# Order of loads and place of the modulation tiles in the first feed-forward block of a hybrid decoder step

## The chip, the cores and the metric

The kernel runs on one core of one Trainium2 chip. Its measure is the device time of one execution in microseconds. Below, TensorE is PE in the profile, VectorE is DVE, ScalarE is ACT, GpSimd is POOL and SyncE is SP.

## The reference

One layer of a decoder for 256 prompt tokens and 8 x 4 sample tokens, 288 in all, of width D = 1024. Only its first part matters here:

```
h = x + 1/2 * g1 * SwiGLU_1(RMSNorm(x) * (1 + sc1) + sh1)
h = h + g2 * W_out[ GDN(hn) ++ MoBA(hn) ],  hn = RMSNorm(h) * (1 + sc2) + sh2
h = h + 1/2 * g3 * SwiGLU_2(RMSNorm(h) * (1 + sc3) + sh3)
(sh, sc, g) x 3 = SiLU(c) @ w_ada + b_ada        # w_ada: 1024 x 9216

def swiglu(x, w_up, w_down):
    gate, up = jnp.split(x @ w_up, 2, axis=-1)   # w_up: 1024 x 5632
    return (jax.nn.silu(gate) * up) @ w_down     # w_down: 2816 x 1024
```

All of it is float32. c has 9 rows: one for the prompt, eight for the samples. A final norm and the caches follow.

## The kernel before, in words

Everything is written out by hand for each engine, with semaphores between them; no scheduler moves anything. Activations lie transposed, features on the 128 partitions, in eight chunks of 128 features by 288 tokens (`h`, `xs`, `hn`). Weights come in tiles of 2 MB into a ring of four slots, `wring`. SP loads them in the order of the list `tiles`, two transfers of 1 MB a tile, and a slot is loaded again when its last reader has signalled (`released`, `load`).

- **Modulation tiles.** w_ada is cut into 18 tiles of 512 columns. `ada_mm(j)` is the product of tile j with SiLU(c) (32 matmuls, line 787), ScalarE copies it out (`ada_copy`, L1467), `ada_T(j)` turns it (line 768), and VectorE adds the bias (`mod_tile`, L1711). Tiles 0 and 1 are the shift of the first norm, tiles 2 and 3 its scale, tiles 4 and 5 its gate.
- **First norm.** `prompt_features` turns x on TensorE, VectorE copies it to `h`, GpSimd squares it, `sumsq` adds the squares with a matmul (L852), ScalarE makes the inverse norm by logarithm and exponential. Then VectorE makes the coefficients (L1726), scales each chunk (`scaled`, L1741) and does five steps for the sample tokens at once for all chunks (L1729 to L1759); ScalarE adds the shift and rounds (`hnR`), and VectorE makes the rest of the rounding (`rest`, L1745). Eight spare matmuls (L941, L942) stand on TensorE ahead of the first up tile.
- **Split products.** Each weight and each activation is split into a rounded part and a rest, and a product is three matmuls (`split_products`, L805 to L807). ScalarE rounds a weight tile in four quarters of two chunks (`round_quarters`, L1434) and VectorE subtracts (`rest_quarters`, L1719).
- **Up tiles.** Tile j gives two hidden chunks, s = 0 and 1, each with a gate and an up bank: 96 matmuls. `up_tile` goes through the chunks of features bank by bank; `first_up_tile` has the chunk outermost, so that it can start on the first chunk alone. ScalarE takes the silu of the gate bank (`gate_silu`) and VectorE multiplies, rounds and subtracts (`hidden`, L1773 to L1781).
- **The loop.** Five turns of two up tiles. TensorE does an up tile, then the transpose of one modulation tile, then the product of the next. VectorE does the even hidden chunk, the rests of quarters 0 and 1 of the next up tile, the odd hidden chunk, the rests of quarters 2 and 3, and then `mod_tile`.
- **Down tiles.** Two halves of the output by three tiles of hidden chunks, 96, 96 and 72 matmuls. Then the second norm and the other two sublayers, which the diff leaves alone.

Of the kernel before, what the change touches and what calls it, by code (L numbers as in the profile page):

```python
# [20 lines left out]
P = 128  # L21
# [37 lines left out]
ADA_TILES = NMOD * D // 512  # L59

# [67 lines left out]
def build_program(nc, a, o):  # L128
    lay, _, cwidth = const_layout()
    with ExitStack() as ctx:  # L130
# [291 lines left out]
        s_wo = [sem(f"s_wout{i}_landed") for i in range(2)]  # L422
# [79 lines left out]
        def halves(t, slot, j=None):  # L502
# [5 lines left out]
            if t[0] == "ada":  # L508
                j = t[1] if j is None else j
                return [(w[:, 4 * k:4 * k + 4, :], wada[:, 4 * k:4 * k + 4, bass.ds(j * 512, 512)]) for k in range(2)]  # L510
# [103 lines left out]
        def _(sp):  # L614
# [8 lines left out]

            load(0)
            load(1)
            sp.wait_ge(s_x, 32)
            for n in range(2, LOOP + 4):
                load(n)
            sp.dma_start(const[:, lay["tri"][0]:cwidth], a["consts"][:, lay["tri"][0]:cwidth]).then_inc(s_cst2, 16)
            with sp.Fori(1, 5) as i:  # L630
                for k in range(4):
# [5 lines left out]
                    else:  # L637
                        j = i * 2 + 6 + k // 2
# [16 lines left out]
            for g in (1, 0):  # L655
                sp.wait_ge(s_PV, 32 - 2 * g)
                for k in range(2):
                    sp.dma_start(wo[g][:, 4 * k:4 * k + 4, :], wout[:, 4 * k:4 * k + 4, 512 * g:512 * g + 512]).then_inc(s_wo[g], 16)
# [14 lines left out]
        def _(pool):  # L673
            pool.dma_start(xin[:, 0:2, :], a["x_prompt"][0].rearrange("(t p) d -> p t d", p=P)).then_inc(s_x, 16)
            pool.dma_start(xin[0:NS, 2, :], a["x_sample"].rearrange("b t d -> (b t) d")).then_inc(s_x, 16)
# [88 lines left out]
        def _(pe):  # L764
# [71 lines left out]
            def normed(ni, k):  # L836

                if k == 0:
                    pe.wait_ge(s_hs, ni + 1)
# [20 lines left out]
            def down(l):  # L860
                for g in range(2):
                    for t in range(3):
# [4 lines left out]
                        pe.wait_ge(s_hid, FC * l + 8 * t + n)  # L867
                        for i in range(4):
                            if l == 0 and g == 0 and t == 0 and i == 3:
                                pe.wait_ge(s_modr, 16)  # L870
# [15 lines left out]
                        if t < 2:  # L886
                            m.then_inc(s_dpart, 1)

# [38 lines left out]

            pe.wait_ge(s_cT, 1)
            ada_mm(0, *tile(("ada", 0)))
            prompt_features()  # L930
# [24 lines left out]
            ada_T(15, 1)  # L955
            pe.wait_ge(s_modr, 15)
# [410 lines left out]
            for g in range(2):  # L1367
                pe.wait_ge(s_wo[g], 32)
# [30 lines left out]
        def _(act):  # L1399
# [20 lines left out]
            def round_quarters(u, qs, i=0, step=0):  # L1420

                t, n = split[u], number[split[u]]
                if 0 in qs:
                    act.wait_ge(s_w[n % RING], i * (8 * step * (1 + (u < S1ST))) + 32 * (n // RING + 1))
# [7 lines left out]
                for q in qs:  # L1432
                    c = quarter(t, q)
# [12 lines left out]
            def norm(ni):  # L1446
# [3 lines left out]
                if ni < 3:  # L1450
                    sh = modT[:, 3 * ni * KD:(3 * ni + 1) * KD, :]
                    for c in range(KD):
                        if ni == 0 and c % 2 == 0:
# [9 lines left out]
            def ada_copy(j, odd):  # L1463
# [768 lines left out]
```

## Time and profile before

| what | us |
|---|---|
| three runs: lowest, median, highest | 893.29, 896.58, 897.94 |
| profiled execution: span (the page gives no other time of it) | 896.0 |
| TensorE busy | 831.4 (93%) |
| VectorE busy | 497.5 (56%) |
| ScalarE busy | 311.2 (35%) |
| GpSimd busy | 118.1 (13%) |
| read from HBM | 199.47 MB, 228 GB/s over the span |

A page counts an engine's busy time over its span; the chain of work that ended last gives 83% of the span to TensorE. Times of rows count from the span's first instruction. "Idle before" is how long the engine stood still ahead of an instruction, with the engine and line that released it. Two matmuls overlap in the pipeline, so that one lasts 0.29 us while the next starts 0.13 us after it. PEclk is the granted clock of TensorE, 1.00 for its upper level.

### The profile page before, as it was taken

The page shows a single profiled execution, that of the slowest core. Times are in us where ns is not written, and L with a number is a line of the kernel's source. Part 1 is how long each engine was busy: PE and PEld are TensorE (multiplying, and loading weights), DVE is VectorE, ACT ScalarE, POOL GpSimd, SP SyncE. Part 2 cuts the span into 40 slices and gives each one's busy share as a digit, 9 for nine tenths or more (in the row PEclk, how much of TensorE's full clock was granted, in tenths as well). Part 3 has the DMA queues.
Part 4 walks back from the last instruction along what each step waited for, and adds up shares of the span by engine and source line. Part 5 has one row for each costly group of instructions (what it writes and reads, how often), then busy time and mean ns, then how long its engine had stood idle before and what let it go on. Part 6 is the DMA issues. An engine that isn't in the chain of part 4 may idle for free.

```text
span 896.0 us, 21613 instructions
## 1 busy us (share of the span) xinstructions
PE 831.4 (93%) x8513; PEld 743.6 (83%) x8513; DVE 497.5 (56%) x936; ACT 311.2 (35%) x562; POOL 118.1 (13%) x209
## 2 busy tenths in 40 slices
PE   3889999999999899989999677998999999999996
PEld 2689999998999899986666554765769999999996
DVE  0363545455155576936788895475457545553363
ACT  1242433333133435466556323000235433442321
POOL 1100000000021000043333232230230000000021
PEclk9999999999999999999999798999999999999998
DMA  9989897878345393257999898797682445543401
GB/s 309 368 277 381 274 310 250 308 249 316 116 165 188 125 346 101 95 204 264 332 354 337 263 346 280 277 363 263 205 276 95 150 136 186 187 147 113 163 1 53
DMA packets 122461, 205.44 MB, mean 229 GB/s; under 512 B 7580, under 2 KB 57142, under 8 KB 122258
## 3 DMA queue, kind: packets, MB, share of 16 engines
q1 hardware_dynamic: 109424, 165.64, 53.9%
q0 software_dynamic: 11648, 38.45, 12.5%
q8 instruction: 54, 0.88, 0.4%
q10 hardware_dynamic: 1314, 0.30, 0.2%
q14 instruction: 21, 0.17, 0.1%
HBM read 199.47 MB, written 4.88 MB: 228 GB/s over the span
## 4 chain that ended last, share of the span: by engine, by line
PE 83%; DVE 8%; DMA 3%; SPq 2%; ACT 2%; issue 1%; POOL 0%; DVEq 0%; POOLq 0%; ACTq 0%
PE bank L805 19%; PE bank L807 19%; PE bank L806 19%; PE bank L768 5%; PE bank L1374 3%; PE bank L787 3%; PE bank L1168 2%; DVE wring_rounded L1719 2%; DMA wring<-in_w_ada 1%; PE bank L1321 1%; PE bank L1317 1%; PE bank L1087 1%; DVE kv L1933 1%; PE bank L1104 1%; DMA kv<-in_cache_v 1%
## 5 line engine op out<-in xcount | busy, mean ns | idle before, releaser
L805 PE MATMUL bank<-hn_rounded,kv_rounded 128*128 128x288 f32 x928 | 277.0, 298 | 7.4 <-DVE wring_rounded L1719 5.5
L806 PE MATMUL bank<-xs_rounded,kv_rounded 128*128 128x288 f32 x928 | 274.4, 296 | 0.0
L807 PE MATMUL bank<-hn_rounded,wring_rounded 128*128 128x288 f32 x928 | 273.7, 295 | 0.0
L1719 DVE TENSOR_TENSOR wring_rounded<-wring,kv_rounded 128x1024 fp32r<-128x1024 f32 (+1 forms) x164 | 188.1, 1197 | 77.1 <-ACT kv_rounded L1434 77.0
L1434 ACT CAST kv_rounded<-wring 128x1024 fp32r<-128x1024 f32 (+1 forms) x164 | 158.4, 1024 | 176.1 <-PE bank L807 123.4
L805 PEld LDWEIGHTS bank<-hn_rounded,kv_rounded 128*128 128x128 f32 x928 | 174.6, 188 | 12.3 <-DVE wring_rounded L1719 7.5
L807 PEld LDWEIGHTS bank<-hn_rounded,wring_rounded 128*128 128x128 f32 x928 | 175.3, 189 | 0.0
L806 PEld LDWEIGHTS bank<-xs_rounded,kv_rounded 128*128 128x128 f32 x928 | 174.8, 188 | 0.0
L805 PE MATMUL bank<-region_rounded,kv_rounded 128*128 128x288 f32 x352 | 105.2, 299 | 1.3 <-DVE modT L1711 1.3
L806 PE MATMUL bank<-region_rounded,kv_rounded 128*128 128x288 f32 x352 | 104.5, 297 | 0.0
L807 PE MATMUL bank<-region_rounded,wring_rounded 128*128 128x288 f32 x352 | 104.2, 296 | 0.0
L1773 DVE TENSOR_TENSOR sgate<-sgate,bank 128x288 f32<-128x288 f32 x44 | 20.0, 455 | 131.1 <-PE bank L807 123.2
L689 POOL TENSOR_TENSOR xs<-h 128x288 f32<-128x288 f32 x21 | 14.0, 666 | 484.5 <-DVE h L1797 484.2
L805 PEld LDWEIGHTS bank<-region_rounded,kv_rounded 128*128 128x128 f32 x352 | 66.7, 189 | 1.5 <-DVE modT L1711 1.5
L807 PEld LDWEIGHTS bank<-region_rounded,wring_rounded 128*128 128x128 f32 x352 | 66.9, 190 | 0.0
L806 PEld LDWEIGHTS bank<-region_rounded,kv_rounded 128*128 128x128 f32 x352 | 66.8, 190 | 0.0
L1401 ACT ACTIVATE sgate<-bank 128x288 f32<-128x288 f32 x44 | 18.1, 411 | 103.6 <-PE bank L807 103.6
L568 POOL DMA_DIRECT2D kv<-in_cache_v x64 | 34.3, 537 | 85.8 <-issue 48.7
L787 PE MATMUL bank<-wring,cT 128*32 128x128 f32 x1152 | 37.5, 287 | 7.3 <-DMA wring<-in_w_ada 7.3
L1601 ACT COPY wring<-bank 128x512 f32<-128x512 f32 x64 | 33.7, 593 | 23.9 <-PE bank L768 23.9
L787 PEld LDWEIGHTS bank<-wring,cT 128*32 128x32 f32 x1152 | 32.9, 116 | 10.5 <-issue 10.1
L1168 PE MATMUL bank<-kv,const 128*32 128x512 f32 x256 | 32.8, 624 | 6.7 <-DMA kv<-in_cache_v 4.9
(317 smaller groups left out, 988.4 us busy)
## 6 DMA issues: line engine op xcount, KB each, us to landing
wring<-in_ffn_up SPq DMA_DIRECT2D x44, 1024.0 KB, 7.7
wring<-in_w_ada SPq DMA_DIRECT2D x36, 1024.0 KB, 10.9
wring<-in_ffn_down SPq DMA_DIRECT2D x16, 1024.0 KB, 7.4
kv<-in_cache_v SPq DMA_DIRECT2D x64, 256.0 KB, 5.0
kv<-in_cache_v POOLq DMA_DIRECT2D x64, 256.0 KB, 5.1
wring<-in_w_in SPq DMA_DIRECT2D x14, 1024.0 KB, 7.9
kv<-in_cache_k SPq DMA_DIRECT2D x44, 256.0 KB, 5.0
kv<-in_cache_k POOLq DMA_DIRECT2D x44, 256.0 KB, 5.3
```

What stands on the lines that cost most here:

```text
L568: eng.dma_start(dst, cache[which][bass.ds(p, 1), :, :].rearrange("a p n -> (a p) n")).then_inc(landed, 16)
L768: return nc.tensor.transpose(out, in_, ident[0:n, 0:n])
L787: m = nc.tensor.matmul(out[32 * g:32 * g + 32, 0:P], cT[:, k, :], wring[:, slot, k, g * P:(g + 1) * P], start=(k == 0), stop=(k == KD - 1) ...
L805: nc.tensor.matmul(out, hi, rhs_hi, start=start, stop=False)
L806: nc.tensor.matmul(out, hi, rhs_lo, start=False, stop=False)
L807: return nc.tensor.matmul(out, lo, rhs_hi, start=False, stop=stop)
L1168: m = mm(ps[7][32 * b4:32 * b4 + 32, :], pT[:, n % 2, y, 32 * b4:32 * b4 + 32], v_page(q, b4), start=(blk == 0 and y == 0), stop=False, ti ...
L1374: m = mm(ps[4 * (1 - g) + i][:, 0:TOK], wo[g][:, k, i * P:(i + 1) * P], mix[:, k, :], start=(k == 4), stop=(k == 3))
L1434: nc.scalar.copy(whiR[:, u % 2, c, :], wring[:, n % RING, c, :]).then_inc(s_whi, 1)
L1601: nc.scalar.copy(ktb[:, c % 2, pair, :], ps[(2 * w + pair) % 3][:, :]).then_inc(s_ktA, 1)
L1719: v.tensor_tensor(wringR[:, slot, c, :], wring[:, slot, c, :], whiR[:, u % 2, c, :], ALU.subtract).then_inc(s_wlo, 1)
L1773: v.tensor_tensor(both, both, ps[2 * odd + 1][:, 0:TOK], ALU.mult).then_inc(s_hm, 1)
```

## The change

- **Loads.** x is loaded by SP, ahead of the modulation tiles, and no longer by GpSimd; SP doesn't wait for it any more. The first up tile comes in two halves of four chunks: the first behind modulation tiles 0 and 1, the second behind 2 and 3. The order of the list is now three modulation tiles, up tile 0, a modulation tile, then up and modulation tiles in turn; tiles 14 and 15 stand among the down tiles.
- **Which modulation tile is which.** By `FIRST_MODS`, the first two loaded are the shift and the scale of chunks 0 to 3, the next two those of chunks 4 to 7.
- **First norm.** VectorE does coefficients, sample steps and scaling for chunks 0 to 3 when two modulation tiles are there, and again for chunks 4 to 7. `first_up_tile` has the products of tile 2 ahead of chunk 2, the transpose of 2 and the product of 3 ahead of chunk 3, the transpose of 3 ahead of chunk 4.
- **Loop.** The modulation product stands between the two hidden chunks of an up tile, and its transpose at the tile's end.
- **Down.** The products of tiles 14 and 15 stand behind down tiles 0 and 1, their transposes inside the next.
- Two quarters of up tile 1 are rounded ahead of the hidden chunks of tile 0.

The diff, cut to its core:

```diff
+FIRST_MODS = (0, 2, 1, 3)
...
-        tiles = [("ada", j) for j in range(ADA_FIRST)] + [("up", 0, 0), ("ada", 4), ("ada", 5)]
+        tiles = [("ada", j) for j in range(3)] + [("up", 0, 0), ("ada", 3)]
         LOOP = len(tiles)
-        for i in range(5):
-            tiles += [("up", 0, 1 + 2 * i), ("ada", 6 + 2 * i), ("up", 0, 2 + 2 * i), ("ada", 7 + 2 * i)]
-        tiles += [("down", 0, g, t) for g in range(2) for t in range(3)]
+        for i in range(10):
+            tiles += [("up", 0, 1 + i), ("ada", 4 + i)]
+        tiles += [("down", 0, 0, 0), ("ada", 14), ("down", 0, 0, 1), ("ada", 15), ("down", 0, 0, 2)]
+        tiles += [("down", 0, 1, t) for t in range(3)]
...
+            sp.dma_start(xin[:, 0:2, :], a["x_prompt"][0].rearrange("(t p) d -> p t d", p=P)).then_inc(s_x, 16)
+            sp.dma_start(xin[0:NS, 2, :], a["x_sample"].rearrange("b t d -> (b t) d")).then_inc(s_x, 16)
             load(0)
             load(1)
-            sp.wait_ge(s_x, 32)
-            for n in range(2, LOOP + 4):
+            for dst, src in first_up_chunks(0):
+                sp.dma_start(dst, src).then_inc(s_early[0], 16)
+            load(2)
+            load(4)
+            for dst, src in first_up_chunks(4):
+                sp.dma_start(dst, src).then_inc(s_w[3], 16)
+            for n in range(LOOP, LOOP + 4):
                 load(n)
...
-            def first_up_tile(l, slot, side):
+            def first_up_tile(l, slot, side, between={}):
                 for k in range(KD):
+                    for part in between.get(k, ()):
+                        part()
...
-            def up_tile(l, j, slot, side):
+            def up_tile(l, j, slot, side, between=None):
                 for s in range(2):
+                    if s and between:
+                        between()
...
+                            if l == 0 and g == 0 and t and i == 1:
+                                ada_T(13 + t, 1 - t % 2, bank=1 + t)
...
+                        if l == 0 and g == 0 and t < 2:
+                            pe.wait_ge(s_hid, FC)
+                            ada_mm(14 + t, *tile(("ada", 14 + t)), bank=t)
...
+            prompt_features()
             pe.wait_ge(s_cT, 1)
             ada_mm(0, *tile(("ada", 0)))
-            prompt_features()
             ada_mm(1, *tile(("ada", 1)))
             param_features()
             ada_T(0, 0)
-            ada_mm(2, *tile(("ada", 2)))
             ada_T(1, 1)
             sumsq(0)
-            ada_T(2, 0)
-            ada_mm(3, *tile(("ada", 3)))
-            ada_T(3, 1)
...
-            first_up_tile(0, number[("up", 0, 0)] % RING, 0)
-            ada_mm(4, *tile(("ada", 4)))
-            ada_mm(5, *tile(("ada", 5)))
-            ada_T(4, 0)
+            first_up_tile(0, number[("up", 0, 0)] % RING, 0,
+                          {2: (lambda: ada_mm(2, *tile(("ada", 2))),),
+                           3: (lambda: ada_T(2, 0), lambda: ada_mm(3, *tile(("ada", 3)))),
+                           4: (lambda: ada_T(3, 1),)})
             with pe.Fori(0, 5) as i:
                 for k in range(2):
-                    slot = (LOOP + 2 * k) % RING
-                    up_tile(0, i * 2 + 1 + k, slot, (1 + k) % 2)
-                    ada_T(i * 2 + 5 + k, (5 + k) % 2)
                     slot = (LOOP + 1 + 2 * k) % RING
-                    par[0] = 6 + k
-                    ada_mm(i * 2 + 6 + k, slot, (s_w[slot], i * 32 + 32 * ((LOOP + 1 + 2 * k) // RING + 1)))
-            ada_T(15, 1)
-            pe.wait_ge(s_modr, 15)
+                    par[0] = k
+                    up_tile(0, i * 2 + 1 + k, (LOOP + 2 * k) % RING, (1 + k) % 2,
+                            lambda: ada_mm(i * 2 + 4 + k, slot, (s_w[slot], i * 32 + 32 * ((LOOP + 1 + 2 * k) // RING + 1))))
+                    ada_T(i * 2 + 4 + k, k)
+            pe.wait_ge(s_modr, 13)
             down(0)
...
-            for j in range(ADA_FIRST):
-                mod_tile(j, j % 2)
-            norm(0)
+            mod_tile(0, 0)
+            mod_tile(1, 1)
+            rest_quarters(0, (0, 1))
+            norm(0, range(4))
+            mod_tile(2, 0)
+            mod_tile(3, 1)
+            norm(0, range(4, KD))
+            rest_quarters(1, (0, 1))
             hidden(0, 0, 0)
             hidden(0, 1, 1)
-            mod_tile(4, 0)
-            rest_quarters(1, range(4))
+            rest_quarters(1, (2, 3))
             with dve.Fori(0, 5) as i:
                 for k in range(2):
                     hidden(0, i * 4 + (2 + 2 * k), 0)
                     rest_quarters(2 + k, (0, 1), i, 2)
                     hidden(0, i * 4 + (3 + 2 * k), 1)
                     rest_quarters(2 + k, (2, 3), i, 2)
-                    mod_tile(i * 2 + (5 + k), 1 - k)
+                    mod_tile(i * 2 + (4 + k), k)
```

How TensorE's instructions stand before, at the border between two up tiles inside the loop (L805 to L807 are the three matmuls of a split product, the L768 row is `ada_T`, the L787 rows are `ada_mm`):

```order
L805 MATMUL bank<-hn_rounded,kv_rounded 128x288 [waits s_hidden]
...
L797 REGISTER_ALU
L801 REGISTER_ALU [waits s_ada_copied]
L768 MATMUL bank<-const,adasb 128x128 [waits s_mod_ready]
L781 ISA
L783 REGISTER_ALU [waits s_w0_landed]
L787 MATMUL bank<-wring,cT 32x128 [waits s_ada_copied]
L787 MATMUL bank<-wring,cT 32x128 x31
L826 ISA
L830 ISA [waits s_hidden]
L805 MATMUL bank<-hn_rounded,kv_rounded 128x288 [waits s_tile_rest]
```

And in the change, from the middle of one up tile to the start of the next (L817 is the former L805, L780 the transpose, L799 the modulation product):

```order
L793 ISA
L795 REGISTER_ALU [waits s_w2_landed]
L799 MATMUL bank<-wring,cT 32x128 [waits s_ada_copied]
L799 MATMUL bank<-wring,cT 32x128 x31
L817 MATMUL bank<-hn_rounded,kv_rounded 128x288 [waits s_hidden]
...
L809 REGISTER_ALU
L780 MATMUL bank<-const,adasb 128x128 [waits s_mod_ready,s_ada_copied]
L842 ISA
L846 ISA [waits s_hidden]
L817 MATMUL bank<-hn_rounded,kv_rounded 128x288 [waits s_tile_rest]
```

The 32 matmuls of the modulation product have moved from the border to mid tile; between the last matmul of a tile and the first of the next, which waits for the rests of its weights, only the transpose is left.

VectorE's order around the same border in the change (L1803 to L1811 are `hidden`, L1745 is `rest_quarters`, L1737 is `mod_tile`):

```order
L1803 TENSOR_TENSOR sgate<-sgate,bank 128x288 [waits s_up_psum,s_silu]
L1809 ISA [waits s_hidden_product]
L1809 COPY region_rounded<-sgate 128x288
L1811 ISA [waits s_hidden_rounded]
L1811 TENSOR_TENSOR region_rounded<-sgate,region_rounded 128x288
L1744 REGISTER_ALU
L1745 TENSOR_TENSOR wring_rounded<-wring,kv_rounded 128x1024 [waits s_tile_rounded]
...
L1737 ISA [waits s_ada_transposed]
```

Nothing moved here: the rests of the next tile's quarters 2 and 3 stand behind the odd hidden chunk, as before.

TensorE in the first up tile of the change, where the prologue's modulation tiles 2 and 3 now stand (the first row is chunk 1, the last one chunk 4):

```order
L817 MATMUL bank<-hn_rounded,kv_rounded 128x288 [waits s_hn_rests,s_hn_chunks]
...
L799 MATMUL bank<-wring,cT 32x128 [waits s_ada_copied,s_w2_landed]
...
L817 MATMUL bank<-hn_rounded,kv_rounded 128x288 [waits s_hn_rests,s_hn_chunks,s_tile_rest]
...
L780 MATMUL bank<-const,adasb 128x128 [waits s_mod_ready,s_ada_copied]
L799 MATMUL bank<-wring,cT 32x128 [waits s_ada_copied,s_w0_landed]
...
L780 MATMUL bank<-const,adasb 128x128 [waits s_mod_ready,s_ada_copied]
L817 MATMUL bank<-hn_rounded,kv_rounded 128x288 [waits s_hn_chunks,s_hn_rests,s_hn_sample_ready,s_tile_rest]
```

Both products and both transposes stood ahead of all up matmuls before; the last transpose is now directly ahead of chunk 4, which waits for what VectorE and ScalarE make of it.

## Rows read from the trace of the kernel before

**Rows 1.** Busy time by stretch, the loop: start:end length, busy (count), PEclk, DMA share.

```profile
79.00:214.00 135.00, 135.00 (x1454) 131.52 (x1457) 64.08 (x100) 44.61 (x63) 0.00 (x0) 1.00 0.84 289
```

**Rows 2.** Timeline of TensorE, border between up tiles: start, us, engine, line, operation.

```profile
93.80 0.27 PE L768 MATMUL bank<-const,adasb 128*128 128x128 f32 x1
...
95.88 0.40 PE L805 MATMUL bank<-hn_rounded,kv_rounded 128*128 128x288 f32 x1
...
108.78 0.27 PE L768 MATMUL bank<-const,adasb 128*128 128x128 f32 x1
```

**Rows 3.** Timeline of TensorE, prologue.

```profile
6.94 0.99 PE L768 MATMUL bank<-const,region 9*128 9x9 f32 x8 [6.94 <-ACT region L1401]
15.27 3.64 PE L787 MATMUL bank<-wring,cT 128*32 128x128 f32 x64 [7.34 <-DMA wring<-in_w_ada]
18.84 6.95 PE L768 MATMUL bank<-const,region 128*128 128x128 f32 x24
25.72 3.00 PE L787 MATMUL bank<-wring,cT 128*32 128x128 f32 x64
28.65 1.35 PE L768 MATMUL bank<-const,region 105*128 105x105 f32 x14
30.64 0.30 PE L768 MATMUL bank<-const,adasb 128*128 128x128 f32 x1 [0.64 <-DVE cst L1702]
...
32.92 4.05 PE L852 MATMUL bank<-xs,const 128*128 128x288 f32 x16
...
39.34 0.33 PE L768 MATMUL bank<-const,adasb 128*128 128x128 f32 x1 [0.39 <-ACT adasb L1467]
...
44.86 0.40 PE L805 MATMUL bank<-hn_rounded,kv_rounded 128*128 128x288 f32 x1 [1.74 <-DVE wring_rounded L1719]
```

**Rows 4.** Waits of TensorE over the span: us in total, times, longest.

```profile
PE bank L805 <- DVE modT L1711: 1.3, 1, 1.3
```

**Rows 5.** DMA issues: count, KB each, median us from issue to landing.

```profile
wring<-in_ffn_down SPq DMA_DIRECT2D x16, 1024.0 KB, 7.4
...
region<-in_x_prompt POOLq DMA_DIRECT2D x1, 1024.0 KB, 11.4
```

**Rows 6.** Timeline of ScalarE and VectorE, first norm.

```profile
37.53 0.44 ACT L1401 ACTIVATE rstd<-rstd 128x288 f32<-128x288 f32 x1
...
40.79 0.48 DVE L1741 SCALAR_TENSOR_TENSOR xs<-h,coef,rstd 128x256 f32<-128x256 f32 x1 [0.16 <-DVE hn L1729]
...
43.25 0.42 DVE L1759 TENSOR_TENSOR xs_rounded<-xs,hn_rounded 128x256 fp32r<-128x256 f32 x1
```

**Rows 7.** Busy time by stretch, around two waits of TensorE; PEclk is third from the end.

```profile
42.00:45.00 3.00, 1.26 (x7) 0.79 (x6) 3.00 (x8) 1.85 (x3) 0.00 (x0) 1.00 1.06 388
64.00:66.00 2.00, 1.86 (x10) 1.63 (x11) 2.00 (x3) 1.58 (x2) 0.00 (x0) 0.86 1.06 375
66.00:68.00 2.00, 2.00 (x10) 2.00 (x9) 1.41 (x2) 0.00 (x0) 0.00 (x0) 0.50 1.10 353
68.00:70.00 2.00, 2.00 (x13) 2.00 (x13) 0.00 (x0) 0.41 (x1) 0.00 (x0) 0.78 1.10 348
```

**Rows 8.** Timelines of TensorE and VectorE, from up tile 0 to up tile 1.

```profile
57.77 3.48 PE L787 MATMUL bank<-wring,cT 128*32 128x128 f32 x120
...
64.06 0.40 PE L805 MATMUL bank<-hn_rounded,kv_rounded 128*128 128x288 f32 x1 [2.33 <-DVE wring_rounded L1719]
...
59.19 0.46 DVE L1781 TENSOR_TENSOR region_rounded<-sgate,region_rounded 128x288 fp32r<-128x288 f32 x1
```

**Rows 9.** Timeline of VectorE at the border of rows 2.

```profile
94.07 0.45 DVE L1773 TENSOR_TENSOR sgate<-sgate,bank 128x288 f32<-128x288 f32 x1 [0.55 <-PE bank L807]
...
95.51 2.35 DVE L1719 TENSOR_TENSOR wring_rounded<-wring,kv_rounded 128x1024 fp32r<-128x1024 f32 x2
```

**Rows 10.** Timeline of TensorE from the last up tile to the first down tile.

```profile
213.69 0.27 PE L768 MATMUL bank<-const,adasb 128*128 128x128 f32 x1
...
217.92 0.40 PE L805 MATMUL bank<-region_rounded,kv_rounded 128*128 128x288 f32 x1 [1.29 <-DVE modT L1711]
```

More of the change, by code:

```diff
@@ L421, in build_program @@
         KUSES = len(range(1, 2 * NBLK, 3))
-        s_wo = [sem(f"s_wout{i}_landed") for i in range(2)]
+        s_early = [sem("s_first_up_then_wout0_landed"), sem("s_wout1_landed")]
         s_pt = sem("s_page_table")
@@ L836, in normed @@
             def normed(ni, k):
-                if k == 0:
-                    pe.wait_ge(s_hs, ni + 1)
+                if k == 0 or ni == 0 and k == 4:
+                    pe.wait_ge(s_hs, ni + 1 + (ni > 0 or k == 4))
                 pe.wait_ge(s_hn, KD * ni + k + 1)
@@ L1367, in _ @@
             for g in range(2):
-                pe.wait_ge(s_wo[g], 32)
+                pe.wait_ge(s_early[g], 32 if g else 64)
                 for part in (range(4, 8), range(4)):
@@ L1423, in round_quarters @@
                 if 0 in qs:
-                    act.wait_ge(s_w[n % RING], i * (8 * step * (1 + (u < S1ST))) + 32 * (n // RING + 1))
+                    if u == 0:
+                        act.wait_ge(s_early[0], 32)
+                    else:
+                        act.wait_ge(s_w[n % RING], i * (8 * step * (1 + (u < S1ST))) + 32 * (n // RING + 1))
                     if u == S1ST:
@@ L1432, in round_quarters @@
                 for q in qs:
+                    if u == 0 and q == 2:
+                        act.wait_ge(s_w[n % RING], 32)
                     c = quarter(t, q)
@@ L1466, in ada_copy @@
                     act.wait_ge(s_adaT, j - 1)
-                nc.scalar.copy(adasb[:, odd, 0:P], ps[4 + odd][:, 0:P]).then_inc(s_adaev, 1)
+                nc.scalar.copy(adasb[:, odd, 0:P], ps[4 + odd if bank is None else bank][:, 0:P]).then_inc(s_adaev, 1)
             def gate_silu(l, f, odd):
@@ L1473, in gate_silu @@
                 fn(sgate[:, odd, :], ps[2 * odd][:, 0:TOK], ACT.Silu).then_inc(s_silu, 1)
-            for j in range(ADA_FIRST):
+            for j in range(2):
                 ada_copy(j, j % 2)
@@ L1719, in rest_quarters, with norm @@
                     v.tensor_tensor(wringR[:, slot, c, :], wring[:, slot, c, :], whiR[:, u % 2, c, :], ALU.subtract).then_inc(s_wlo, 1)
-            def norm(ni):
+            def norm(ni, chunks=range(KD)):
+                first, last = chunks[0], chunks[-1]
+                cs = slice(first, last + 1)
+                n = len(chunks)
+                step = 4 * ni + 4 * (ni > 0 or first > 0)
                 if ni < 3:
-                    dve.wait_ge(s_modr, (ADA_FIRST, 16, ADA_TILES)[ni])
+                    dve.wait_ge(s_modr, (ADA_FIRST, 16, ADA_TILES)[ni] if last == KD - 1 else 2)
                     sh = modT[:, 3 * ni * KD:(3 * ni + 1) * KD, :]
-                    own(v.scalar_tensor_tensor(coef[:, :, :], modT[:, (3 * ni + 1) * KD:(3 * ni + 2) * KD, :], 1.0,
-                                           nw[:, KD * ni:KD * ni + KD].unsqueeze(2).to_broadcast([P, KD, NR]), ALU.add, ALU.mult))
-                    smp4_ = hn[:, :, SEQ:TOK].rearrange("p c (b t) -> p c b t", b=NB)
-                    own(v.tensor_tensor(smp4_, h[:, :, SEQ:TOK].rearrange("p c (b t) -> p c b t", b=NB),
-                                        coef[:, :, 1:NR].unsqueeze(3).to_broadcast([P, KD, NB, NT]), ALU.mult))
+                    own(v.scalar_tensor_tensor(coef[:, cs, :], modT[:, (3 * ni + 1) * KD + first:(3 * ni + 1) * KD + last + 1, :], 1.0,
+                                           nw[:, KD * ni + first:KD * ni + last + 1].unsqueeze(2).to_broadcast([P, n, NR]), ALU.add, ALU.mult))
+                    smp4_ = hn[:, cs, SEQ:TOK].rearrange("p c (b t) -> p c b t", b=NB)
+                    own(v.tensor_tensor(smp4_, h[:, cs, SEQ:TOK].rearrange("p c (b t) -> p c b t", b=NB),
+                                        coef[:, cs, 1:NR].unsqueeze(3).to_broadcast([P, n, NB, NT]), ALU.mult))
                     v.sem_inc(s_smp, 1)
```

80 lines of the change are left out of this document (43 added, 37 removed).

## The prediction

> **What bounds the kernel now.** I read TensorE's busy time and clock by stretch first, then the border between two up tiles in its timeline, then the timeline of the prologue and the waits. In the loop of the first feed-forward block TensorE is never idle: 135 of 135 us busy, at full clock [rows 1]. A loop turn lasts from one modulation transpose to the next, 93.80 to 108.78, 14.98 us; the modulation tile with its transpose is 2.08 of it, from 93.80 to the first up matmul at 95.88 [rows 2], which leaves 12.9 for the 96 matmuls of an up tile, 0.134 each. What can be won lies ahead of the loop: the first up matmul starts at 44.86, after waits for the activation of c, for modulation tile 0 and for the norm [rows 3]. After the loop TensorE waits 1.3 us for a modulation tile on VectorE [rows 4].
>
> **Part 1, the start.** From the rows, in the new order. The transposes of c end at 7.94 [rows 3]. x now heads SP's queue; its landing has no row for that queue. Bounds: not before 7.94, when TensorE is first free, and not after 12.9, its 11.4 us from issue to landing as now, counted from the same 1.5 [rows 5]. I take 8.0: little more than a megabyte stands before it. Transposes of x 6.95 us, to 15.0. Modulation tiles 0 and 1 at the slow durations they have now, 3.64 and 3.00 [rows 3], with about a microsecond lost to the landing of tile 1: to 22.5. Parameters 1.35, then the copies as now (0.64 of waiting) and two transposes: 24.8. Sum of squares 4.05, to 28.9; logarithm and exponential end 1.0 later, 29.9 (36.97, the end of the 4.05, to 37.97 now, [rows 3, 6]). From the first scaled chunk to the last sample step is 2.88 us, 40.79 to 43.67 [rows 6]; with the five sample steps half as long I estimate 2.3, so 32.2. The eight spare products take 3.6 us, as now from 39.5 to 43.1, and end at 32.5. **First up matmul at 32.5 instead of 44.86.** The first half of its weights is rounded by then: ScalarE has nothing else between tile 1 and the sum of squares.
>
> But only the 48 matmuls of four chunks can run, 6.45 us, and modulation tiles 2 and 3, which were paid before 44.86, now stand inside, 2 x 2.08. The transpose of tile 3 starts at about 43.0. From that transpose to the first matmul took 39.34 to 44.86, 5.52 us [rows 3]; by the shorter sample steps 4.9. **A new wait** of some 4.6 us, in mid tile: coefficients, scaling, rounding and one quarter's rest in a row, and nothing queued on TensorE to cover it. The second half starts at 47.9 and ends at 54.35. A wait of 2.33 us after a modulation tile now brings the clock to its lower level, 1.2 GHz: granted 0.86, 0.50 and 0.78 in the three stretches from 64 to 70, which is 2 x (0.14 + 0.50 + 0.22) = 1.72 us lost [rows 7, 8]; the wait of 1.74 us before 44.86 did not [rows 3, 7]. 4.6 is past both: I add 1.72, so 56.1. Against 57.77, where the first up tile ends now [rows 8], that is **-1.7 us**. Bounds: -3.4 without the lower clock, +3.2 with x at 12.9.
>
> **Part 2, up tile 1.** Now modulation tiles 4 and 5 and a transpose follow, then the wait of 2.33, then the lower clock; the tile ends at 78.82 (93.80 - 14.98). In the change two quarters of its weights are ready beforehand, and the modulation tile stands within. TensorE waits 0.95 for the first hidden chunk, whose banks it writes, and for quarters 2 and 3, which VectorE makes after both hidden chunks: these end at 59.65, 1.9 behind the tile [rows 8], so the quarters come at +3.1 and +4.3, where TensorE wants them at +2.55 (12 matmuls into the tile) and then +3.9: 0.55 and 0.4. Tile and modulation tile are 12.9 + 1.9. End at 56.1 + 16.7 = 72.8, so **-6.0** so far. These waits are in pieces with matmuls between; I count no lower clock.
>
> **Part 3, the nine borders from up tile 1 to up tile 10.** Work per turn is unchanged, the cover is not. At a border VectorE starts the odd hidden chunk when the tile has ended, 94.07, and only then the rests of quarters 2 and 3 of the next tile, from 95.51, two in 2.35 us [rows 9]: quarter 2 at 96.75, quarter 3 at 97.9. TensorE wants quarter 2 after 12 matmuls. Now it gets to its first up matmul at 95.88 because the modulation tile stands between [rows 2], and wants quarter 2 at 97.5 and quarter 3 at 98.3: no wait, by 0.75 and 0.4. In the change only the transpose is left between, so the first up matmul is at 94.0, quarter 2 is wanted at 95.6 and waited for 1.15 us, and quarter 3 another 0.35. VectorE's order has not changed. So 1.5 us x 9 = **+13.5**. Bounds: 0.9 and 2.1 a border, if the ends of the records are off by the 0.3 us that a matmul lasts: 8 to 19. The modulation tile in mid tile hides nothing there: the second half's banks have long been read.
>
> **Part 4, up tile 10 to the first down tile.** The down tile wants all four quarters, 4.1 us behind the end of tile 10 (213.69 + 4.1 = 217.8). Now 217.92 [rows 10]: modulation tile 15 and its transpose lie under that wait. In the change nothing does, and the wait is as long: **0**. The lower clock after it stays as it is.
>
> **Part 5, the down tiles.** Modulation tiles 14 and 15 with transposes, 2 x 2.08 = **+4.2**, uncovered, since TensorE has no waits there. Down weights now land an issue slot later; each tile lasts 12.9 us against 7.4 us from issue to landing [rows 5], so this costs nothing; if that cover were gone it would be a landing, some 7 us. The other queues: POOL loses two issues and only sets three buffers earlier, ScalarE's own loads stay ahead of its table load.
>
> **Sum.** At the end of up tile 1 the change is 6.0 us ahead; + 13.5 + 0 + 4.2 makes **+11.7 us**. The page gives the profiled execution by its span, 896.0, and no other time of it; the runs shown have a median of 896.58, so it stands 0.6 below. 896.0 + 11.7 = **907.7 us**. About 0.5%, 4.5 us, is what a measurement of this kernel can tell from no change.
>
> **A rule against the change.** The trace has one short wait, 1.74 us between dense products, that left the clock at its upper level, 2.4 GHz [rows 3, 7]; so I count each border's 1.5 us as just that. The Trainium skill, "TensorE: Matmul & The Clock Gate", section "A second HAM failure mode: psum-queue depth-cycling", says that frequent short idles between groups of matmuls can make the clock swing between its levels. By that rule each of the nine borders would also cost what the wait at 64 did, and the sum would be 923.2 (worked out under the first rival); by the row it stays 907.7.
>
> **Rivals.**
> - *The clock swings in the loop.* For it: 2.33 us brought it down at 64, and the border's wait has two pieces close together. Against: between the pieces stand dense matmuls, and 1.74 us did not. 9 x 1.72 = 15.5 more: 923.2 us. It decides from a granted clock under 1.00 in the loop.
> - *The quarters come in time.* If VectorE had the rests of quarters 2 and 3 done within 1.8 us of the tile's end (transpose and 12 matmuls), the borders would cost nothing: 907.7 - 13.5 = 894.2, not slower; without the lower clock of part 1, 892.5. For it: ScalarE has rounded both by the tile's end, so VectorE could. Against: the order keeps the odd hidden chunk in front, which waits for the tile's end.
> - *The loads bring no earlier start.* If x in SP's queue lands as late as now, 12.9 against 8.0, the first up tile gains 4.9 less: 912.6. For it: ScalarE's small loads share the engines. Against: no software queue any more.
>
> **How the numbers follow.** The forecast has 0.66, the swinging clock 0.10, the timely quarters 0.16, the late x 0.08. The likeliest case's own range is 903 to 913 (parts 1 and 3 between their nearer bounds). The range 894 to 915 takes in the late x, and half of the timely quarters; it leaves out the swinging clock and the other half. Slower by over 0.5% means above 901.1: 0.83, nearly all but the timely quarters; within 0.5% 0.11; faster 0.06.
>
> **What would show it.** First up matmul near 32, an idle stretch of 4 to 5 us in mid tile around 43 to 48, then 0.50 in the clock. Loop turns of 16.5 us in place of 14.98, with waits of TensorE on VectorE's rest at quarter 2 (about 1.2) and quarter 3 (0.3). The first down matmul near 225. Turns of 15 us would make the prediction wrong in its largest term; turns of 18 us would mean the clock.

## The result and the profile after

| | before | after |
|---|---|---|
| median of four runs each, us | 896.69 (893.29 to 897.94) | 913.32 (912.49 to 915.04) |
| profiled execution: time, span, us | span 896.0 | 912.49, span 910.8 |
| first up matmul, us | 44.86 | 31.43 |
| one turn of the loop, us | 14.98 | 16.70 |
| last up tile's end to first down matmul, us | 4.23 | 4.17 |

The change is slower: ratio 1.0213, 95% interval 1.0178 to 1.0248, or +16.6 us between the medians. I had forecast +11.7 on the span, 907.7 us. Between the two spans it is +14.8; the other 1.8 is where the two profiled executions lie against their medians (taken up under "the base" below).

**The start is as early as hoped, and a wait opens in mid tile.** TensorE's timeline of after, prologue, with the columns of [rows 3]:

```profile
6.96 7.87 PE L780 MATMUL bank<-const,region 9*128 9x9 f32 x32 [6.96 <-ACT region L1418]
14.75 3.21 PE L799 MATMUL bank<-wring,cT 128*32 128x128 f32 x64
19.58 1.95 PE L799 MATMUL bank<-wring,cT 128*32 128x128 f32 x64 [1.62 <-DMA wring<-in_w_ada]
...
31.43 0.37 PE L817 MATMUL bank<-hn_rounded,kv_rounded 128*128 128x288 f32 x1
...
42.13 0.27 PE L780 MATMUL bank<-const,adasb 128*128 128x128 f32 x1
...
46.94 0.61 PE L817 MATMUL bank<-hn_rounded,kv_rounded 128*128 128x288 f32 x1 [4.54 <-DVE wring_rounded L1745]
...
56.35 0.39 PE L817 MATMUL bank<-hn_rounded,kv_rounded 128*128 128x288 f32 x1 [0.75 <-DVE region_rounded L1811]
```

x is there when c has been turned: all 32 transposes are one group from 6.96. The first up matmul is 13.4 us earlier than in [rows 3]. But behind the transpose of modulation tile 3, at 42.13, TensorE stands still for 4.54 us until VectorE has the rest of the second half's weights. After that wait it runs at the lower level of its clock, as the windows show (third from the end is the granted clock, as in [rows 7]):

```profile
44.00:46.00 2.00, 0.00 (x0) 0.00 (x0) 2.00 (x8) 1.91 (x4) 0.00 (x0) 0.67 1.05 387
46.00:48.00 2.00, 1.06 (x4) 1.06 (x5) 2.00 (x5) 0.99 (x3) 0.00 (x0) 0.50 0.74 274
48.00:50.00 2.00, 2.00 (x11) 2.00 (x10) 2.00 (x4) 1.98 (x3) 0.00 (x0) 0.50 0.08 32
50.00:52.00 2.00, 2.00 (x12) 2.00 (x12) 1.88 (x2) 1.02 (x1) 0.00 (x0) 0.62 0.00 0
```

**Each border in the loop has a new wait.** The loop, to be held against [rows 1], where TensorE was busy for 135 of 135 us, and then one turn on TensorE, to be held against [rows 2]:

```profile
79.00:223.00 144.00, 134.25 (x1414) 126.97 (x1413) 60.45 (x94) 43.73 (x63) 0.00 (x0) 1.00 0.72 251
```

```profile
89.03 0.27 PE L780 MATMUL bank<-const,adasb 128*128 128x128 f32 x1
89.06 0.38 PE L817 MATMUL bank<-hn_rounded,kv_rounded 128*128 128x288 f32 x1
...
92.02 0.40 PE L817 MATMUL bank<-hn_rounded,kv_rounded 128*128 128x288 f32 x1 [1.13 <-DVE wring_rounded L1745]
...
93.15 0.40 PE L817 MATMUL bank<-hn_rounded,kv_rounded 128*128 128x288 f32 x1
...
97.34 1.95 PE L799 MATMUL bank<-wring,cT 128*32 128x128 f32 x64
99.23 0.40 PE L817 MATMUL bank<-hn_rounded,kv_rounded 128*128 128x288 f32 x1
...
105.73 0.27 PE L780 MATMUL bank<-const,adasb 128*128 128x128 f32 x1
```

The first 48 matmuls of the tile take from 89.06 to 97.34, 8.28 us; the second 48, from 99.23 to 105.73, take 6.50 for the same work. VectorE stands to the tile's end just as in [rows 9], 0.27 us for the hidden chunk and 1.71 for the rests, here after 89.03:

```profile
89.30 0.46 DVE L1803 TENSOR_TENSOR sgate<-sgate,bank 128x288 f32<-128x288 f32 x1 [3.87 <-PE bank L819]
...
90.74 2.35 DVE L1745 TENSOR_TENSOR wring_rounded<-wring,kv_rounded 128x1024 fp32r<-128x1024 f32 x2
```

So VectorE is not slower; TensorE comes earlier for the same thing. The granted clock is 1.00 through the whole stretch.

**The first down tile starts as late behind the loop as before**, and has more of the lower clock after it ([rows 10] for before):

```profile
222.63 0.27 PE L780 MATMUL bank<-const,adasb 128*128 128x128 f32 x1
...
226.80 0.58 PE L817 MATMUL bank<-region_rounded,kv_rounded 128*128 128x288 f32 x1 [3.90 <-DVE modT L1737]
```

```profile
226.00:228.00 2.00, 1.20 (x5) 1.23 (x6) 0.94 (x3) 0.00 (x0) 0.00 (x0) 0.50 1.03 392
228.00:230.00 2.00, 2.00 (x10) 2.00 (x9) 0.00 (x0) 0.00 (x0) 0.00 (x0) 0.50 1.05 399
230.00:232.00 2.00, 2.00 (x11) 2.00 (x10) 0.34 (x1) 1.41 (x2) 0.00 (x0) 0.50 1.05 392
232.00:234.00 2.00, 2.00 (x15) 2.00 (x15) 2.00 (x3) 2.00 (x3) 0.00 (x0) 0.89 1.05 386
```

The 3.90 is put down to `modT`, which VectorE makes right behind the last two rests; the down tile wants all four quarters of its weights, and these come out of the same queue just before. Experiment 1 shows that the rests are what it waits for: there the first down tile starts at 209.95, ahead of that `modT` at 211.64. In the waits of the whole span both stand out, 1.3 for the second in [rows 4]:

```profile
PE bank L817 <- DVE wring_rounded L1745: 16.6, 12, 4.5
...
PE bank L817 <- DVE modT L1737: 3.9, 1, 3.9
```

The 16.6 is 4.54 in mid tile, nine times 1.13 at the borders, 0.41 in up tile 1 and 1.4 in the second feed-forward block, which stood there before too. Nine turns lose 9 x 1.72 = 15.5: the view of waits shows 1.13 of each 1.72, and only the distance from one transpose to the next shows the rest.

### The profile page after: what moved, and what is told of

Its sections match the earlier page's. It is cut to its first block, busy times and chain, and to the rows that moved or that the text cites. A ratio compares the mean times of both kernels' runs of the same rounds, so it can differ in the third digit from the quotient of the medians.

```text
span 910.8 us, 21633 instructions
## 1 busy us (share of the span) xinstructions
PE 838.6 (92%) x8513; PEld 745.7 (82%) x8513; DVE 498.4 (55%) x942; ACT 310.7 (34%) x562; POOL 116.9 (13%) x207
## 4 chain that ended last, share of the span: by engine, by line
PE 43%; DVE 5%; DMA 2%; SPq 2%; issue 1%; ACT 1%; DVEq 0%; POOLq 0%; ACTq 0%
PE bank L817 8%; PE bank L819 8%; PE bank L818 8%; PE bank L1391 3%; PE bank L780 3%; PE bank L1185 2%; PE bank L1338 1%; PE bank L1334 1%; DVE kv L1967 1%; DMA kv<-in_cache_v 1%; PE bank L1104 1%; PE bank L1325 1%; DMA wring<-in_cache_k 1%; SPq L570 1%; PE bank L1121 1%
## 5 line engine op out<-in xcount | busy, mean ns | idle before, releaser
L817 PE MATMUL bank<-hn_rounded,kv_rounded 128*128 128x288 f32 x928 | 280.3, 302 | 20.1 <-DVE wring_rounded L1745 16.6
L1745 DVE TENSOR_TENSOR wring_rounded<-wring,kv_rounded 128x1024 fp32r<-128x1024 f32 (+1 forms) x164 | 188.2, 1197 | 61.0 <-ACT kv_rounded L1456 61.0
L817 PEld LDWEIGHTS bank<-hn_rounded,kv_rounded 128*128 128x128 f32 x928 | 174.8, 188 | 30.3 <-DVE wring_rounded L1745 23.4
L817 PE MATMUL bank<-region_rounded,kv_rounded 128*128 128x288 f32 x352 | 106.1, 301 | 3.9 <-DVE modT L1737 3.9
L1803 DVE TENSOR_TENSOR sgate<-sgate,bank 128x288 f32<-128x288 f32 x44 | 20.0, 454 | 148.5 <-PE bank L819 141.7
L817 PEld LDWEIGHTS bank<-region_rounded,kv_rounded 128*128 128x128 f32 x352 | 67.1, 191 | 4.5 <-issue 4.5
L799 PE MATMUL bank<-wring,cT 128*32 128x128 f32 x1152 | 36.2, 280 | 1.6 <-DMA wring<-in_w_ada 1.6
L799 PEld LDWEIGHTS bank<-wring,cT 128*32 128x32 f32 x1152 | 31.5, 113 | 4.9 <-issue 2.7
```

The lines of the kernel that those rows point to most:

```text
L799: m = nc.tensor.matmul(out[32 * g:32 * g + 32, 0:P], cT[:, k, :], wring[:, slot, k, g * P:(g + 1) * P], start=(k == 0), stop=(k == KD - 1) ...
L817: nc.tensor.matmul(out, hi, rhs_hi, start=start, stop=False)
L1745: v.tensor_tensor(wringR[:, slot, c, :], wring[:, slot, c, :], whiR[:, u % 2, c, :], ALU.subtract).then_inc(s_wlo, 1)
L1803: v.tensor_tensor(both, both, ps[2 * odd + 1][:, 0:TOK], ALU.mult).then_inc(s_hm, 1)
```

## The experiments

My theory: at a border VectorE must finish the odd hidden chunk and then two rests; the modulation product stood on TensorE just there and covered it; in mid tile it covers nothing. Rivals: the new start (other loads, halves of the norm) upsets the loop; the lower clock is the loss; VectorE has become the bound. The first four kernels were timed together, the kernel before at 894.77 us (median of 15); the last two together, before at 895.32 (median of 23).

**1. Take the lateness away and leave the product in mid tile.** In the kernel after, ScalarE rounds and VectorE subtracts all four quarters ahead of the odd hidden chunk:

```diff
                     hidden(0, i * 4 + (2 + 2 * k), 0)
-                    rest_quarters(2 + k, (0, 1), i, 2)
+                    rest_quarters(2 + k, range(4), i, 2)
                     hidden(0, i * 4 + (3 + 2 * k), 1)
-                    rest_quarters(2 + k, (2, 3), i, 2)
                     mod_tile(i * 2 + (4 + k), k)
```

and the same for `round_quarters` on ScalarE.

> The changed kernel, in whose loop ScalarE rounds and VectorE subtracts all four quarters of the next up tile ahead of the odd hidden chunk; TensorE's order is untouched. Theory (the borders lost their cover: nine waits on the rests of quarters 2 and 3, each 1.72 us of a loop turn of 16.70): turns of about 15.0 us, so 15.4 us less, and the wait of 3.9 us ahead of the first down tile gone with the 2.7 us of lower clock behind it; 912.5 - 22 = about 890 us, faster than the kernel before. Rival (the modulation product in mid tile costs TensorE time by itself, by switching between kinds of matmuls or by the banks): turns stay near 16.7 us, time near 912.

Measured: 891.32 us (889.03 to 895.14), ratio to before 0.9967 (0.9945 to 0.9989). VectorE's timeline at a border:

```profile
100.00 4.63 DVE L1744 TENSOR_TENSOR wring_rounded<-wring,kv_rounded 128x1024 fp32r<-128x1024 f32 x4 [1.57 <-ACT kv_rounded L1456]
105.38 0.46 DVE L1802 TENSOR_TENSOR sgate<-sgate,bank 128x288 f32<-128x288 f32 x1 [0.75 <-PE bank L819]
```

All four rests are done before the tile's last bank is, and VectorE then waits for TensorE. `mod_tile` follows itself at 106.82, 121.80, 136.77: turns of 14.97. In the waits of TensorE on the rests in the first 260 us there is no border any more, only mid tile and up tile 1 are left:

```profile
PE bank L817 <- DVE wring_rounded L1744: 4.9, 2, 4.5
```

One order of ScalarE's and VectorE's queues takes back the whole loss with the new start and the product in mid tile kept. That the start upsets the loop, that VectorE is the bound, or that the product in mid tile costs TensorE time by itself, falls. The wait before the first down tile is gone as well: the last transpose is at 209.92, the down tile at 209.95.

**2. Put the product back at the border**, in the kernel after, with ScalarE's copy of it behind the rounding (that part of the edit, and the arguments of the wait, are cut here):

```diff
-                    up_tile(0, i * 2 + 1 + k, (LOOP + 2 * k) % RING, (1 + k) % 2,
-                            lambda: ada_mm(i * 2 + 4 + k, slot, (s_w[slot], ...)))
+                    up_tile(0, i * 2 + 1 + k, (LOOP + 2 * k) % RING, (1 + k) % 2)
+                    ada_mm(i * 2 + 4 + k, slot, (s_w[slot], ...))
                     ada_T(i * 2 + 4 + k, k)
```

> The changed kernel, with only the modulation product of the loop put back to the border, ahead of its transpose, and ScalarE's copy of it behind the rounding; VectorE's order is untouched. Theory of the lost cover: no wait on the rests, but the transpose now waits about 0.5 us for the copy that is right ahead of it; turns of about 15.5 us in place of 16.70, so 9 x 1.2 = 11 us less: about 902 us. Rival (the loss lies in the start, the order of loads or the tiles among the down tiles): no change, 912.

Measured: 900.45 us (896.44 to 904.84), ratio 1.0064 (1.0032 to 1.0095). Waits of TensorE in the first 260 us:

```profile
PE bank L817 <- DVE wring_rounded L1745: 6.1, 6, 4.5
PE bank L780 <- ACT adasb L1492: 4.6, 10, 0.5
...
PE bank L817 <- DVE modT L1737: 1.3, 1, 1.3
```

Beside the 4.5 in mid tile the waits on the rests are 1.6 us together, where nine borders of after hold 10.2, and the wait before the down tile is the 1.3 that it was before. Turns last 15.6 and 16.0 to 16.1 us in alternation, not 14.98, and most of that is the edit's own: the transpose of a tile now stands right behind its own product and waits 0.46 us for ScalarE's copy, ten times, and at every other border TensorE then waits for a rest as well. In the kernel before, the transpose at a border is that of the tile before, whose copy is long there. So this is no clean undoing; its direction and its two shrunken waits speak for the cover. Nor is the clock behind the wait ahead of the down tile what it was: in before the wait of 1.29 us is followed by 0.50, here one of 1.33 us by 1.00. The first two rows are this run's first down matmul and a window behind it, the third is the window of before:

```profile
220.98 0.37 PE L817 MATMUL bank<-region_rounded,kv_rounded 128*128 128x288 f32 x1 [1.33 <-DVE modT L1737]
222.00:224.00 2.00, 2.00 (x18) 2.00 (x17) 0.00 (x0) 0.00 (x0) 0.00 (x0) 1.00 1.05 399
220.00:222.00 2.00, 2.00 (x11) 2.00 (x10) 2.00 (x3) 0.19 (x1) 0.00 (x0) 0.50 1.05 410
```

**3. Take away only the lower clock of the first up tile.** Ten spare products of 256 columns (two instructions each in the trace) on TensorE in the mid tile's wait:

```diff
-                            4: (lambda: ada_T(3, 1),)})
+                            4: (lambda: ada_T(3, 1), lambda: [mm(ps[4][:, 0:256], ones, const[:, 0:256], start=True, stop=True) for _ in range(10)])})
```

> The changed kernel, with ten spare products of 256 columns on TensorE in the wait of 4.5 us in the middle of the first up tile (they are read by nobody). Theory (that wait, being idle, brings TensorE's clock to its lower level until 51.5): granted clock 1.00 from 44 to 52 and the tile's end 2.3 us earlier, about 910 us. Rival (the clock falls for another reason, or the spare products delay chunk 4): time the same or up to 1 us longer.

Measured: 909.13 us (906.81 to 915.43), ratio 1.0186 (1.0145 to 1.0227). TensorE's timeline, and the clock:

```profile
42.79 4.48 PE L965 MATMUL bank<-const 128*128 128x256 f32 x20
47.49 0.40 PE L817 MATMUL bank<-hn_rounded,kv_rounded 128*128 128x288 f32 x1 [0.22 <-DVE wring_rounded L1745]
...
54.88 0.40 PE L817 MATMUL bank<-hn_rounded,kv_rounded 128*128 128x288 f32 x1 [0.75 <-DVE region_rounded L1811]
```

```profile
48.00:50.00 2.00, 2.00 (x18) 2.00 (x17) 2.00 (x4) 2.00 (x3) 0.00 (x0) 1.00 0.11 43
```

The clock stays at 1.00 where it was 0.50, and the loop's turns stay at 16.70. The intervals of this kernel and of after overlap, so by time alone the gain can't be told from none; by the trace the lower clock there cost 2.0 us: from the first matmul of the second half to the first of up tile 1 it is 9.41 us in after (46.94 to 56.35) and 7.39 here (47.49 to 54.88), both with a wait of 0.75 at the end. It is not the loss. (Reckoned from the windows of after, as the prediction does, it would be 2.3. That is somewhat too much, since at 0.50 one matmul follows another after 0.24 us (227.42 to 227.66 in after) and at 1.00 after 0.13, which is less than a factor of two.)

**4. The suspected part alone.** In the kernel before, only the modulation product moves into mid tile; loads, norm and down tiles stay as they were:

```diff
-                    up_tile(0, i * 2 + 1 + k, slot, (1 + k) % 2)
-                    ada_T(i * 2 + 5 + k, (5 + k) % 2)
...
-                    ada_mm(i * 2 + 6 + k, slot, (s_w[slot], ...))
+                    up_tile(0, i * 2 + 1 + k, (LOOP + 2 * k) % RING, (1 + k) % 2,
+                            lambda: ada_mm(i * 2 + 6 + k, slot, (s_w[slot], ...)))
+                    ada_T(i * 2 + 5 + k, (5 + k) % 2)
```

> The kernel before, with one part of the change alone: the modulation product of the loop stands between the two hidden chunks of an up tile and no longer at the border; loads, first norm, first up tile and down tiles stay as before. Theory of the lost cover: turns of 16.7 us in place of 14.98 from up tile 1 to up tile 10, +15.4 us: about 912 us. Rival (the loss belongs to the other parts of the change): 897 us.

Measured: 911.79 us (908.85 to 916.65), ratio 1.0201 (1.0158 to 1.0244): as slow as the whole change. Turns are 16.70 again, and the two waits are those of after, on this kernel's own lines (4.1 of the 14.3 us lie ahead of the loop and stood there before):

```profile
PE bank L805 <- DVE wring_rounded L1720: 14.3, 11, 2.3
...
PE bank L805 <- DVE modT L1712: 3.8, 1, 3.8
```

This one move is enough to make nearly all of the loss. By the trace the first down matmul comes 17.3 us later than before (235.23 for 217.92): 15.4 are the nine borders, and the other 1.9 is about one modulation product, that of the last tile, which before lay under the wait ahead of the down tile. What the other parts do together is small in time, whichever way.

This run also has the wait of after ahead of the down tile, with no product under it, 3.84 us for 3.90. Yet the lower clock behind it costs 1.7 us by the windows, as before, and not the 2.8 of after, and from the first down matmul to the second norm it takes the 73.87 us of before (235.23 to 309.10):

```profile
234.00:236.00 2.00, 0.77 (x5) 0.78 (x6) 2.00 (x5) 1.14 (x2) 0.00 (x0) 0.96 0.95 347
236.00:238.00 2.00, 2.00 (x10) 2.00 (x9) 2.00 (x3) 0.00 (x0) 0.00 (x0) 0.50 1.03 378
238.00:240.00 2.00, 2.00 (x12) 2.00 (x12) 1.95 (x2) 0.00 (x0) 0.00 (x0) 0.69 1.05 410
```

**5. Everything that helped, together.** Experiment 1, the spares of experiment 3, and all four quarters of up tile 1 ahead of the hidden chunks of tile 0.

```diff
-            round_quarters(1, (0, 1))
+            round_quarters(1, range(4))
             gate_silu(0, 0, 0)
             gate_silu(0, 1, 1)
-            round_quarters(1, (2, 3))
```

> The kernel after, with VectorE and ScalarE doing all four quarters of the next up tile ahead of the odd hidden chunk (as in e1_rests_first), the same for up tile 1 behind the first up tile, and ten spare products in the wait in mid tile of the first up tile (as in e3_spares). If the loop lost its time only to the quarters that came late, and the lower clock in the first up tile was a consequence of the idle stretch, the gains add up: the 891.3 us of e1_rests_first less about 2.3 us of lower clock, less about 1 us of waits in up tile 1: 888 us, loop turns of 15.0 us, granted clock 1.00 from 40 us on. If the first up tile is held by something else than the clock (the quarters of its second half), the spares only take the place of idle time and the gain over e1_rests_first is under 1 us: 890.5 to 891.5.

Measured: 890.32 us (885.44 to 895.67), ratio 0.9955 (0.993 to 0.998). Mid tile, and what follows it:

```profile
42.30 4.48 PE L965 MATMUL bank<-const 128*128 128x256 f32 x20
47.00 0.40 PE L817 MATMUL bank<-hn_rounded,kv_rounded 128*128 128x288 f32 x1 [0.22 <-DVE wring_rounded L1743]
55.55 0.39 PE L817 MATMUL bank<-hn_rounded,kv_rounded 128*128 128x288 f32 x1 [1.92 <-DVE region_rounded L1809]
```

The clock is 1.00 from 40 on and turns are 14.97, as the first theory had it; up tile 1 ends at 70.52, against 72.32 in after. But the reordered quarters only changed what up tile 1 waits for: the hidden chunks come later now, and TensorE waits 1.92 us for the banks that they free, in place of 0.75 and 0.41. Of the 3.3 us expected over experiment 1 the ratios show about one, nearer to the second theory's 890.5 than to 888, and their intervals overlap: not settled by time. Its median is the lowest of all that I ran, under before and after.

**6. The reordered rests without the change.** The kernel before, with the edit of experiment 1 alone.

> The kernel before, with only the order of VectorE and ScalarE in the loop changed: all four quarters of the next up tile ahead of the odd hidden chunk. Its loop had no waits, so its turns stay at 14.98 us; what can shrink is the wait of about 4 us from the end of up tile 10 to the first down tile (1.3 us of it idle, with 1.7 us of lower clock behind it): 896.5 less 1.5 to 3 us, 893.5 to 895. If the gain of e1_rests_first came from this order alone and not from the start of the change, this kernel gives it whole: 891 to 892. If the hidden chunk, which now comes 2.4 us later, holds TensorE's next pair of banks, turns grow beyond 15.0 us and the time goes above 897.

Measured: 892.43 us (889.6 to 898.22), ratio 0.9978 (0.9956 to 1.0), 2.9 us under before where 1.5 to 3 was expected; the interval just reaches 1. Turns stay at 14.98. TensorE's timeline behind the last up tile, and the clock there:

```profile
212.24 0.27 PE L768 MATMUL bank<-const,adasb 128*128 128x128 f32 x1
212.44 1.95 PE L787 MATMUL bank<-wring,cT 128*32 128x128 f32 x64
214.85 0.33 PE L768 MATMUL bank<-const,adasb 128*128 128x128 f32 x1 [0.46 <-ACT adasb L1467]
214.95 0.37 PE L805 MATMUL bank<-region_rounded,kv_rounded 128*128 128x288 f32 x1
```

```profile
218.00:220.00 2.00, 2.00 (x17) 2.00 (x17) 2.00 (x3) 0.73 (x1) 0.00 (x0) 1.00 1.05 409
```

The wait of 1.29 before the down tile and the lower clock behind it are gone. From the last up tile to the first down matmul it is 2.71 us for 4.23, and from there to the second norm 72.33 for 73.87: 1.5 + 1.5 us, which is about the whole gain. So the better order would have been worth some 3 us to the kernel before as well; whether the clock's half of that is there in every execution is not known, since in experiment 2 the same wait left the clock at 1.00. What the new start adds to it (0.9967 against 0.9978, with overlapping intervals) can't be told from nothing. I tried no kernel with the change's start and the loop of before exactly.

## Why the prediction was right and where it was too small

The mechanism and its sign were right: the borders lose their cover, and that outweighs the earlier start. The step that failed is the size of its largest term, the wait at a border in part 3: forecast 1.5 us, measured 1.72. Two smaller steps add to it: the lower clock behind the first down tile, taken as unchanged in part 4, and a span read as a device time.

- **Part 1, right, 0.7 us too late.** x landed in time (experiments 1 and 2, with the same loads, wait 0.58 and 0.33 us for its sample rows). The first up matmul came at 31.43, not 32.5; the mid tile's wait was 4.54 for 4.6, with the second half at 46.94 for 47.9. The lower clock behind it cost 2.0 for 1.72 (experiment 3). The first up tile ends at about 55.4, where I had 56.1. The late x falls. That it came so close is in part luck: the kernels with this prologue have their first up matmul at 31.43 (after), 31.50, 31.99, 33.86 and 36.67, the last with the clock at 0.50 from 22 to 30.
- **Part 2, right.** Up tile 1 ends at 72.32 (78.82 before): -6.5 for -6.0. The first hidden chunk's banks, quarter 2 and quarter 3 hold it up by 0.91, 0.57 and 0.23 us (matmuls at 56.35, 58.60 and 59.74, due at 55.44, 58.03 and 59.51), for 0.95, 0.55 and 0.4.
- **Part 3, the right mechanism, and the step that failed: its size.** I said 1.5 us a border, from 1.15 and 0.35; it is 1.72, so 15.4 us (72.32 to 222.63 is nine turns of 16.70, against 14.98) for 13.5. I placed the first up matmul 0.2 behind the transpose, because a modulation product stands so in the timeline of before; it comes 0.03 behind (89.03, 89.06). Its thirteenth matmul was then due at 90.72 and came at 92.02: 1.30, not 1.15. Quarter 3 was due at 92.92 and came at 93.15: 0.23. And after each wait the second matmul follows 0.24 behind the first and not 0.13, twice 0.1. That is 1.73. VectorE's half of the working held to 0.04 us: quarter 2 at 2.99 behind the tile's end for 2.95, quarter 3 at 4.12 for 4.1. So what went wrong is TensorE's half, when it wants the quarters and what it loses behind a wait. Experiments 1 and 4 show the cause from both sides.
- **Part 4, the wait right, the clock behind it not.** 4.17 us from the last up tile to the first down tile, for 4.1. "The lower clock after it stays as it is" was wrong for this execution: from the first down matmul to the sum of squares of the second norm it is 2.5 us more than in experiment 1, whose clock stays at 1.00 there (79.19 and 76.67), while before it is 1.5 more than in experiment 6 (73.87 and 72.33). That is another 1.0. That the idle time is 3.90 in place of 1.29 is not shown to be the reason: experiment 4 idles for 3.84 and has the 73.87 of before.
- **Part 5, right apart from that.** Over the same stretch, 226.80 to 305.99, the change takes 79.19 us for 73.87 (217.92 to 291.79): +5.3. At full clock it is 76.67 for 72.33, so the two modulation tiles cost 4.3 for my 4.2, and the rest is the 1.0:

```profile
305.99 0.75 PE L862 MATMUL bank<-xs,const 128*128 128x288 f32 x2 [1.69 <-POOL xs L704]
291.79 0.75 PE L846 MATMUL bank<-xs,const 128*128 128x288 f32 x2 [1.69 <-POOL xs L692]
286.62 0.75 PE L862 MATMUL bank<-xs,const 128*128 128x288 f32 x2 [1.69 <-POOL xs L704]
287.28 0.75 PE L846 MATMUL bank<-xs,const 128*128 128x288 f32 x2 [1.70 <-POOL xs L692]
```

  The rows are those of after, before, experiment 1 and experiment 6.
- **The sum.** -6.5 + 15.4 - 0.1 + 5.3 is +14.2 at the second norm (305.99 for 291.79), and +14.8 on the span with 0.6 in the rest of the program. I had +11.7: 1.9 lie in the borders, 1.1 in the down tiles with their lower clock, 0.6 in the rest, less 0.5 at the start. The 0.6 can't be told from nothing: from the second norm to the end, where all eight kernels do the same work, their profiled executions take from 600.4 us (experiment 4) to 606.6 (experiment 1).
- **The base.** I added to the span of before, 896.0, and called the result a device time. In after the device time is 1.7 us above its span (912.49, 910.8), so 907.7 was 1.7 too low before any term was wrong. The last 0.8 is the distance of after's profiled execution from the median. 3.1 + 1.7 + 0.8 is the 5.6 between 907.7 and 913.32. If the device time of before's profiled execution lies as far above its span as after's does, an estimate, it is 897.7, 1.0 above the median of before; this and the 0.8 are the difference between +14.8 and +16.6.
- **The rivals.** The timely quarters did not come to pass by themselves; experiment 1 made them come, and then the time is 891.32, under the 892.5 to 894.2 worked out for it; the wait before the down tile goes as well. The swinging clock is out: granted 1.00 through nine borders with waits of 1.13 us. The rule that the Trainium skill gives in "TensorE: Matmul & The Clock Gate", section "A second HAM failure mode: psum-queue depth-cycling", as I had applied it, would have made the clock swing there; this trace does not agree. In the prologue a single idle stretch of 4.54 did bring it down, and filling that stretch kept it up (experiment 3). But my reason for leaving the swing out was thin: I had set a wait of 1.74 that left the clock up against one of 2.33 that did not, while in the same trace one of 1.29, ahead of the first down tile, is followed by 0.50 (the window under experiment 2).

## What to carry to other kernels

Work that looks like a cost on the bounding engine may be the cover of another engine's chain: before moving it, find what comes due right behind it and on which queue that is made. When cover must go, move the other queue first; here an edit to VectorE's and ScalarE's order (rounding and rests of the next tile ahead of the hidden chunk that waits for the tile's end) turned a ratio of 1.0213 into 0.9967. Measure a loop by the distance between two equal instructions: the view of waits showed only 1.13 us of each 1.72 lost.

## What I had not expected of the hardware

- A wait on TensorE costs more than its length: the matmul after it is followed 0.23 to 0.24 us later and not 0.13 (92.02 to 92.25, 93.15 to 93.39 in after). It is the same behind a modulation product, without a wait (99.23 to 99.46). A transpose, whose weights are 128*128, is followed by an up matmul with weights of the same size after 0.03 us (89.03 to 89.06), by a modulation product, whose weights are 128*32, only after 0.20 (93.80 to 94.00 in before).
- What the lower clock costs behind an idle stretch is no constant, as I had taken it, and the length of the wait does not decide it. Reckoned from the windows, as in the prediction, it is nothing after waits of 1.13 and 1.74 us and 1.72 after 2.33 in the prologue of before. Ahead of the first down tile it is 1.72 after 1.29 in before, nothing after 1.33 in experiment 2, 2.8 after 3.90 in after and 1.7 after 3.84 in experiment 4. Behind the wait of 4.54 in mid tile, the same instructions each time, it is 2.3 in after, 1.6 in experiment 2 and 2.7 in experiment 1. What decides it these runs do not show.
- The same instructions start up to 5.2 us apart from one execution to the next in the prologue: the first up matmul at 31.43 in after, 33.86 in experiment 1 and 36.67 in experiment 2, at 44.86 in before and 42.20 in experiment 6, none of whose edits touches it. A profiled execution alone can't show a gain of that size; terms were taken between instructions of the same execution instead.
